# Two masks amid attention units, the up projection's low parts on VectorE, and another order of the first loads

### Which function is being tuned?

```python
scores = jnp.einsum('bthd,bsd->bths', qi, ki_all) * IDX_DIM ** -0.5
index = jnp.einsum('bth,bths->bts', wi, jax.nn.relu(scores))
index = jnp.where(visible[None], index, -jnp.inf)
_, sel = lax.top_k(index, topk)                  # 256 of up to 1024 keys
...
logits = jnp.einsum('bthd,btkhd->bthk', q, k_sel) * HEAD_DIM ** -0.5 + bias
p = jax.nn.softmax(logits, axis=-1)
...
mix = jnp.concatenate([rw_out, att_out], axis=-1) @ w_out
x = layer_norm(DEEPNORM_ALPHA * x + mix, ln1_g, ln1_b)
up = x @ ffn_w_up                                # 1024 -> 2 x 2816
conv = sum(padded[:, j:j + T] * ffn_conv_w[j] for j in range(CONV_W)) + ffn_conv_b
h = jax.nn.silu(conv) * u_lin
x = layer_norm(DEEPNORM_ALPHA * x + h @ ffn_w_down, ln2_g, ln2_b)
```

### Which lines change?

At the start, the lookup tables come in two transfers instead of eight and the token columns in eight instead of four. The first slab's low part is made by VectorE in two halves, straight from the unscaled slab; ScalarE evicts every second bias tile. The masks of the last two query blocks (896 and 1024 keys) are not written after the selection but in five steps each, amid attention units 9 to 13 and 15 to 19, into other scratch space. In the up projection VectorE makes all low parts, the third token sum and the low part of the third slab; GpSimd keeps two small copies for each tile.

```diff
+MASK_STEPS = {**{9 + n: (6, n) for n in range(5)}, **{15 + n: (7, n) for n in range(5)}}
+BIAS_BY = ("dve", "act")
...
             load_slab(0)
-            for g in range(4):
-                sp.dma_start(RB[...], i["rb"]).then_inc(lookup_in, 16)
-                sp.dma_start(OHT[...], i["oht"]).then_inc(lookup_in, 16)
-            for q in range(4):
-                sp.dma_start(XF[:, 2 * q:2 * q + 2, :], i["xt"][:, 2 * q:2 * q + 2, :]).then_inc(x_in[q], 16)
+            sp.dma_start(words(RB0, 2 * H), four_times(i["rb"], 2 * H)).then_inc(lookup_in, 16)
+            sp.dma_start(OHT, four_times(i["oht"], 3 * P)).then_inc(lookup_in, 16)
+            for k in range(KT):
+                sp.dma_start(XF[:, k, :], i["xt"][:, k, :]).then_inc(x_in[k], 16)
...
# ScalarE
-            split(0)
-            for q in range(4):
-                act.wait_ge(x_in[q], 16)
-                act.activation(XH[:, 2 * q:2 * q + 2, :], XF[:, 2 * q:2 * q + 2, :], ACT.Copy, scale=XS).then_inc(x_hi, 1)
+            act.wait_ge(slab_in[0], 16)
+            act.activation(WH[0]..., STG[0], ACT.Copy, scale=WSC).then_inc(slab_hi, 1)
+            for k in range(KT):
+                if k == 1:
+                    for h in range(1, H, 2):
+                        b = wait_job(act, ("bias", h))
+                        act.activation(BST[:, h, :], b[:, 0:3 * P], ACT.Copy).then_inc(freed["act"], 1)
+                act.wait_ge(x_in[k], 16)
+                act.activation(XH[:, k, :], XF[:, k, :], ACT.Copy, scale=XS).then_inc(x_hi, 1)
...
# VectorE, start
+            first_slab_low(0)
-            for h in range(H):
+            for h in range(0, H, 2):
                 b = wait_job(dve, ("bias", h))
                 dve.tensor_copy(BST[:, h, :], b[:, 0:3 * P]).then_inc(freed["dve"], 1)
-            for q in range(4): ...
+            for k in range(KT):
+                if k == 2:
+                    first_slab_low(1)
+                dve.wait_ge(x_hi, k + 1)
+                dve.scalar_tensor_tensor(XL[:, k, :], XF[:, k, :], XS, XH[:, k, :], ALU.mult, ALU.subtract).then_inc(x_lo, 1)
...
# VectorE, masks
+            late_masks = {j for j, n in MASK_STEPS.values()}
+            for k in (TQ - 2, *range(TQ - 2)):
+                if k + 2 not in late_masks:
+                    for n in range(5):
+                        mask(k, n, RWTMP)
+            dve.sem_inc(mask_ready, 2)
...
+                if kind == "av" and u in MASK_STEPS:
+                    j, n = MASK_STEPS[u]
+                    mask(j - 2, n, MASKTMP)
+                    if n == 4:
+                        dve.sem_inc(mask_ready, 1)
...
# VectorE, up projection
+            dve.scalar_tensor_tensor(WL[w % NRING]..., STG[w % NSTAGE], WSC, WH[w % NRING]..., ALU.mult, ALU.subtract).then_inc(slab_lo, 1)
...
                 if f == 0:
                     token_lo(0, 0, 1)
                     up_sums(UP_PLAIN)
+                    dve.wait_ge(tf_ready, 2)
+                    token_sum(2, ((TF[1], quarter(XH, 0, 0)), (quarter(XL, 0, 0), ALU.subtract)))
+                    up_lo(UP_PLAIN)
+                    token_lo(2, 2, 2)
                 if f == 1:
-                    token_lo(1, 1, 2)
+                    token_lo(1, 1, 3)
...
                     up_sums(UP_PLAIN + 1)
+                    token_lo(3, 0, 4)
+                if f == 2:
+                    up_lo(UP_PLAIN + 1)
...
                 up_conv(f)
+                if f + 2 < FT:
+                    up_lo(f + 2)
...
# GpSimd, up projection
-            split(SL_UP + 2)
-            ... third token sum (three operations) and its low part
             for f in range(FT):
                 ...
-                if 0 < f < FT - 2:
-                    up_lo(f + 2)
```

More of the change, by code:

```diff
@@ L176, in plan_banks @@
     for h in range(H):
-        b.add(("bias", h), "dve")
+        b.add(("bias", h), BIAS_BY[h % 2])
     cols(SL_QI)
@@ L556, in step_kernel @@
         WIS = const(1)
+        RB0 = cursor[0]
         RB = const(2, H)
@@ L614, in step_kernel @@
         consts_in = sem("consts_in")
-        tables_in, lookup_in = sem("tables_in"), sem("lookup_in")
-        x_in = [sem(f"x_in{q}") for q in range(4)]
+        tables_in, lookup_in, first_low = sem("tables_in"), sem("lookup_in"), sem("first_low")
+        x_in = [sem(f"x_in{k}") for k in range(KT)]
         x_hi, x_lo = sem("x_hi"), sem("x_lo")
@@ L1877, in step_kernel @@
         hd = nc.dram_tensor("hd", [HSPILL, P, TOK], F32, kind="Internal").ap()
-        h_out, tp_chain = sem("h_out"), sem("tp_chain")
+        h_out = sem("h_out")
         h_in = [sem(f"h_in{q}") for q in range(3)]
-        tf_ready, t3f_ready, t_hi, t3_hi, t_lo, t3_lo = (sem(n) for n in ("tf_ready", "t3f_ready", "t_hi", "t3_hi", "t_lo", "t3_lo"))
+        tf_ready, t_hi, t_lo = (sem(n) for n in ("tf_ready", "t_hi", "t_lo"))
         part_filled, part_read, q_ready, c22_ready = (sem(n) for n in ("part_filled", "part_read", "q_ready", "c22_ready"))
@@ L2001, in up_products @@
                         pe.wait_ge(slab_lo, SL_UP + f + 1)
[L2002 to L2005, removed]
+                    if i == 0 and c in (1, 3, 5):
+                        pe.wait_ge(t_lo, (2, 3, 4)[c // 2])
                     for n in range(2):
@@ L2108, in late_scalar @@
                                    b.rearrange("p (k t) -> p k t", k=4)[:, :, 0:tn], ACT.Copy, scale=XS).then_inc(x1_hi, 1)
-            split(SL_UP + 2)
+            w = SL_UP + 2
+            act.wait_ge(slab_in[w % NSTAGE], 16 * (w // NSTAGE + 1))
+            slab_free(act, w - NRING)
+            act.activation(WH[w % NRING].rearrange("p a b -> p (a b)"), STG[w % NSTAGE], ACT.Copy, scale=WSC).then_inc(slab_hi, 1)
+            act.sem_inc(slab_scaled, 1)
             def token_hi(q):
-                act.wait_ge(t3f_ready if q == 2 else tf_ready, 1 if q == 2 else (1, 2, None, 3)[q])
-                act.activation(TH[q], TF[(0, 1, 2, 0)[q]], ACT.Copy).then_inc(t3_hi if q == 2 else t_hi, 1)
+                act.wait_ge(tf_ready, (1, 2, 3, 4)[q])
+                act.activation(TH[q], TF[(0, 1, 2, 0)[q]], ACT.Copy).then_inc(t_hi, 1)
             def up_scale(f):
@@ L2158, in late_scalar @@
                     token_hi(0)
+                if f == 1:
                     token_hi(1)
-                    token_hi(2)
                 if f == 2:
@@ L2171, in late_scalar @@
                     up_scale(UP_PLAIN)
+                    token_hi(2)
+                    up_hi(UP_PLAIN)
                 if f == 1:
-                    up_hi(UP_PLAIN)
                     up_scale(UP_PLAIN + 1)
@@ L2293, in up_sums, with up_lo @@
                 dve.sem_inc(sums_ready, 1)
+            def up_lo(f):
+                for g, (c0, c1) in enumerate(UP_GROUPS):
+                    if g < 3:
+                        dve.wait_ge(uw_hi, 3 * (f - UP_PLAIN) + g + 1)
+                    else:
+                        dve.wait_ge(slab_hi, SL_UP + f + 1)
+                    s = slice(512 * c0, 512 * c1)
+                    dve.scalar_tensor_tensor(UWL[f % 2][:, s], up_source(f, g), 1.0, UWH[f % 2][:, s], ALU.mult,
+                                             ALU.subtract).then_inc(uw_lo if g < 3 else slab_lo, 1)
             def up_conv(f):
@@ L2312, in late_vector @@
             token_sum(1, ((quarter(XH, 1, 1), TF[0]), (quarter(XL, 1, 1), ALU.add)))
+            w = SL_UP + 2
+            dve.wait_ge(slab_lo, w)
+            dve.wait_ge(slab_hi, w + 1)
+            dve.scalar_tensor_tensor(WL[w % NRING].rearrange("p a b -> p (a b)"), STG[w % NSTAGE], WSC,
+                                     WH[w % NRING].rearrange("p a b -> p (a b)"), ALU.mult, ALU.subtract).then_inc(slab_lo, 1)
             for f in range(UP_PLAIN):
@@ L2338, in late_vector @@
                     up_sums(UP_PLAIN)
+                    dve.wait_ge(tf_ready, 2)
+                    token_sum(2, ((TF[1], quarter(XH, 0, 0)), (quarter(XL, 0, 0), ALU.subtract)))
+                    up_lo(UP_PLAIN)
+                    token_lo(2, 2, 2)
                 if f == 1:
-                    token_lo(1, 1, 2)
-                    dve.wait_ge(t_lo, 2)
+                    token_lo(1, 1, 3)
+                    dve.wait_ge(t_lo, 3)
                     token_sum(0, ((quarter(XH, 1, 0), TF[1]), (quarter(XL, 1, 0), ALU.add)))
-                    token_lo(3, 0, 3)
                     up_sums(UP_PLAIN + 1)
+                    token_lo(3, 0, 4)
+                if f == 2:
+                    up_lo(UP_PLAIN + 1)
             def up_h(f):
@@ L2431, in late_gpsimd @@
             split(SL_UP + 1)
[L2432 to L2448, removed]
             for f in range(FT):
@@ L2457, in late_gpsimd @@
                 pool.tensor_copy(CN[:, f, 2:].rearrange("p (b x) -> p b x", x=2), sampled_up(u, NT, 2)).then_inc(cn_ready, 1)
-                if f == 0:
-                    pool.wait_ge(t3_hi, 1)
-                    pool.tensor_tensor(THL[2], TF[2], TH[2], ALU.subtract).then_inc(t3_lo, 1)
-                if 0 < f < FT - 2:
```

(70 more changed lines are left out.)

8 lines of the change are left out of this document (1 added, 7 removed).

### What did one profiled run look like?

How to read it: one execution, slowest core, us unless ns; L and a number is a source line. 1 busy time by engine, 2 the same in 40 slices (tenths; PEclk the granted TensorE clock), 3 DMA queues, 4 the chain that set the end, 5 groups by cost and what they waited for, 6 DMA issues and landing times.

```text
span 1684.4 us, 41519 instructions
## 1 busy us (share of the span) xinstructions
PE 1551.6 (92%) x17667; PEld 1206.1 (72%) x17667; DVE 1180.4 (70%) x2371; ACT 734.9 (44%) x1282; POOL 504.5 (30%) x270
## 2 busy tenths in 40 slices
PE   6899999979998787999879998599999999999998
PEld 4576666654677566676657875488888888888887
DVE  3699999995768655777632788799999997200046
ACT  4733222114678546566553233455555554322110
POOL 3332111003220211112122025566556664221100
PEclk9999999988999788889889999799999999999999
DMA  8123121343530203000104210111222222921001
GB/s 303 48 76 127 51 85 57 102 137 104 170 85 22 69 12 118 22 22 23 54 20 174 88 67 1 50 51 51 89 77 90 77 89 76 349 76 51 26 29 76
DMA packets 53417, 138.84 MB, mean 82 GB/s; under 512 B 17650, under 2 KB 24562, under 8 KB 45394
## 3 DMA queue, kind: packets, MB, share of 16 engines
q1 hardware_dynamic: 52146, 135.13, 23.6%
q0 software_dynamic: 1088, 1.05, 0.2%
HBM read 106.44 MB, written 29.72 MB: 81 GB/s over the span
## 4 chain that ended last, share of the span: by engine, by line
PE 65%; DVE 26%; ACT 4%; issue 3%; SPq 2%; DMA 1%; DVEq 0%; ACTq 0%
PE bank L2602 61%; DVE arena L3006 12%; PE bank L2765 2%; DVE arena L2966 1%; PE bank L1073 1%; DVE arena L3026 1%; DVE arena L2272 1%; DVE arena L2275 1%; PE bank L1018 1%; DVE arena L3042 1%; SPq L966 1%; DVE arena L3024 1%; DVE arena L3027 1%; DVE arena L2300 0%; DVE arena L3020 0%
## 5 line engine op out<-in xcount | busy, mean ns | idle before, releaser
L2602 PE MATMUL bank<-arena 64*64 64x64 f32 (+11 forms) x16960 | 1466.9, 281 | 113.9 <-DVE arena L2329 21.2
L2602 PEld LDWEIGHTS bank<-arena 128*128 128x128 f16 (+7 forms) x16960 | 1128.5, 123 | 451.5 <-issue 134.8
L3118 POOL TENSOR_TENSOR arena<-arena 128x2048 f16<-128x2048 f32 x34 | 140.4, 4131 | 462.0 <-ACT arena L2808 449.5
L2447 POOL TENSOR_TENSOR arena<-arena 128x1024 f16<-128x1024 f32 x76 | 202.8, 2697 | 89.6 <-ACT arena L2129 89.6
L3006 DVE TENSOR_SCALAR_CACHE_REDUCE arena<-arena 128x384 bf16<-128x384 f32 (+6 forms) x231 | 196.9, 916 | 1.2
L2807 ACT ACTIVATE arena<-arena 128x2048 f16<-128x2048 f32 x34 | 64.8, 1905 | 162.4 <-PE bank L2602 135.5
L1824 POOL TENSOR_TENSOR arena<-arena 128x512 f32<-128x512 f32 x40 | 54.5, 1371 | 261.3 <-PE bank L2602 129.0
L2824 ACT ACTIVATE arena<-bank 128x352 f32<-128x352 f32 x72 | 33.2, 462 | 188.5 <-PE bank L2602 188.5
L3145 POOL TENSOR_TENSOR arena<-arena 128x512 f32<-128x512 f32 (+1 forms) x32 | 38.4, 1204 | 193.5 <-DVE arena L3075 109.9
L2402 DVE COPY arena<-bank 128x256 f32<-128x256 f32 x4 | 1.7, 425 | 121.5 <-PE bank L2602 121.5
L2186 ACT ACTIVATE arena<-bank 128x264 f32<-128x264 f32 x114 | 43.7, 390 | 83.3 <-PE bank L2602 83.3
(11 more groups left out here) (292 smaller groups left out, 1495.6 us busy)
## 6 DMA issues: line engine op xcount, KB each, us to landing
arena<-slabs SPq DMA_DIRECT2D x53, 1024.0 KB, 4.9
arena<-kcache SPq DMA_DIRECT2D x32, 256.0 KB, 3.0
arena<-vcache SPq DMA_DIRECT2D x32, 256.0 KB, 3.0
prw<-arena SPq DMA_DIRECT2D x42, 176.0 KB, 1.9
hd<-arena SPq DMA_DIRECT2D x11, 528.0 KB, 2.7
arena<-xt SPq DMA_DIRECT2D x4, 1056.0 KB, 8.6
x1d<-arena SPq DMA_DIRECT2D x8, 512.0 KB, 2.6
arena<-x1d SPq DMA_DIRECT2D x1, 4096.0 KB, 19.1
```

The lines of the kernel that those rows point to most:

```text
L2447: pool.tensor_tensor(UWL[f % 2][:, s], up_source(f, g), UWH[f % 2][:, s], ALU.subtract).then_inc(uw_lo if g < 3 else slab_lo, 1)
L2602: return nc.tensor.matmul(out, lhsT, rhs, start=start, stop=stop, skip_group_check=True)
L3118: pool.tensor_tensor(WL[r].rearrange("p a b -> p (a b)"), STG[s], WH[r].rearrange("p a b -> p (a b)"), ALU.subtract).then_inc(slab_lo, 1)
```

### How fast was the old version?

| | |
|---|---|
| median of 3 runs | 1686.72 us (1684.39 to 1686.95) |
| the profiled execution's own time | 1686.14 us |
| its span | 1684.4 us |
| TensorE busy | 1551.6 us (92%) |
| VectorE busy | 1180.4 us (70%) |
| ScalarE busy | 734.9 us (44%) |
| GpSimd busy | 504.5 us (30%) |
| mean granted TensorE clock | 0.954 |
| TensorE / VectorE busy from 420 to 450 us (attention) | 27.46 / 23.42 us |
| TensorE / VectorE busy from 1034 to 1077 us (entry of the up projection) | 23.96 / 35.51 us |
| TensorE / VectorE busy from 1165 to 1260 us (steady up tiles) | 95.00 / 89.60 us |

### What happened to the run time?

Faster: a run takes 0.81% less time than it did.

| | before | after |
|---|---|---|
| time, median | 1686.84 us (4 runs, 1684.39 to 1689.89) | 1673.76 us (4 runs, 1671.32 to 1673.78) |
| ratio to before, 95% interval | | 0.9919 [0.9901, 0.9937] |
| profiled execution: own time, span | 1686.14, 1684.4 us | 1671.32, 1669.7 us |
| mean granted clock of TensorE | 0.954 | 0.958 |

What follows compares the result with a forecast made beforehand. The prediction took the start as bound by data, TensorE as waiting for VectorE at the selection's end and the up projection's entry; 4.3 + 7.4 - 4 + 9 = 17 us gave 1670 us, range 1659 to 1682.

Steps and rivals of the forecast that it cites:

- an earlier start: Kernel start: halved token copies give a first column product at about 12.6 us, so index scores and selection come 4.3 us earlier.
- a gap of TensorE: Selection's end: TensorE stands 9.38 us while VectorE builds masks; moving two masks wins 7.4 us, about 2 us stay.
- masks that come back amid attention: Attention units: ten moved mask operations return; 4 us exposed, the rest hidden behind TensorE and the cached values.
- the entry of the up projection: Up projection's entry: without GpSimd beside it VectorE is 20 to 25 us shorter, inherited work costs about 14; 9 us go.
- The rival forecast, 1692 us: Whole kernel: VectorE itself is the limit, so inherited low parts and all 12 us of masks land; slower, chance 0.04.
- In the steady tiles TensorE is already full: no change: Up projection's steady tiles, after its entry: TensorE is already full, so the change brings no gain there.

### Why the total came out as forecast, and which of its steps did not

The forecast was 1670 us; 1673.76 was measured, 13.1 us less than before by the medians. It summed four terms: 4.3 us from an earlier start, 7.4 from a gap of TensorE, less 4 us for masks that come back amid attention, and 9 from the entry of the up projection, 17 in all. The entry carried the result, for the reason forecast. The start and the cost of the masks were mis-sized, and in the trace a gain that nobody forecast made up for a part of it: that the total came so near is in part luck.

**The main cause: in the up projection's entry VectorE's operations are no longer lengthened by GpSimd's beside them.** The entry is the stretch from the first product of the up projection to the product that waits longest for VectorE. Forecast: 20 to 25 us less of VectorE's time by taking GpSimd away, some 14 us of inherited work, 9 us net. Measured: the entry went from 79.3 to 68.6 us, 10.7 gained. VectorE's operations had lost 24.9 us there to GpSimd's company (the excess over 2.36 us of each 2112-column addition and low part, the same for the smaller ones), it took over 13.5 us of work (the low part of the third slab, the third token sum with its low part, the low parts of one tile), and its busy time fell from 70.33 to 58.60. Two runs show it from both sides. With the up projection's work alone put back on GpSimd the kernel took 1684.85 us, 11.1 more, and an entry of 79.4 us. With the changed kernel left as it is and seven additions put on GpSimd that nobody waits for, it took 1699.86, 26.1 us more: VectorE's addition of 2.36 us took 6.23 while GpSimd worked, and 2.36 again when it did not. The up projection's part of the change alone, in the kernel before, gave an entry of 68.6 us and 7.4 us of time, with an interval of 4 to 11. The Trainium skill ("SBUF — State Buffer", section "Who interferes with whom") says that a VectorE instruction with two inputs in SBUF contends with a GpSimd instruction that reads SBUF, over shared ports that are an exclusive lock; the 2.36 and 6.23 us agree with it.

**The rival forecast, 1692 us, fell for the same reason.** It held that VectorE itself is the limit, so that the low parts it inherits and all 12 us of the moved masks land on the path. VectorE is the limit of the entry, but its time there got shorter by taking work from GpSimd. On the masks the rival was nearer than the forecast, as is told below.

**"In the steady tiles TensorE is already full: no change" held.** VectorE lost 18 of 234 us in a stretch of 260, and TensorE was busy for 260.00 in both.

**The start's 4.3 us were the step that failed most.** They came from an estimated first product at 12.6 us; it began at 16.17, against 16.97 before. The estimate halved the copies of the tokens and took the rest to be there. But that product waits for a low part that VectorE makes behind the evictions of the bias tiles, and these wait for the lookup tables. The tables in two transfers landed at 9.66 us, where in eight they landed at 7.85. So the evictions, though shared with ScalarE, ended at 14.86 us where they had ended at 14.56, and what was gained is that the low part behind them covers one tile instead of two (1.2 us for 2.3).

In this trace the end of the columns came 3.1 us earlier (48.55 for 51.67), as the products ran without a break from the first. Four other kernels with the new start ended them at 48.61 to 51.59 us, so that gain is not the start's by itself. Of the 3.1 us two thirds were lost again over the index scores, where the granted clock was 0.81 and 0.72 from 52 to 60 and from 60 to 72 us, instead of 1.00. That is not settled as an effect of the new start either: two kernels with the same start showed 1.00 in both stretches, and one with the old start 1.00 and 0.72. With the old start put back the time was 1671.97 us, no difference from 1673.76 that the runs can tell.

**The gap at the selection's end was right, the cost of the masks was not.** The gap was to give 7.4 of its 9.38 us; it gave 8.2 (1.21 us remain). The masks' return was put at 4 us, with the rest hidden behind TensorE and the cached values. It took the whole lead: 10.3 us at 412 us were none at 465.82 (465.36 before), and 6.4 of them went over the first mask. Then 2.8 us came back, as the kernel before waits 2.75 us for the cached values there and the changed one does not; this much was hidden. Another 1.6 went at 508.53 us, where 42 products took 5.73 us instead of 4.09, at a granted clock of 0.69 instead of 1.00. The ten operations cost 17.8 us amid the units where they had cost 12.3 ahead of them: an operation over 896 keys that had taken

```profile
359.51 1.15 DVE L3043 SCALAR_TENSOR_TENSOR arena<-arena 128x896 f32<-128x896 f32 x1
```

took 2.19 us. An addition of the mask biases on GpSimd began 0.03 us ahead of it, and the same company may have lengthened it; no run took it away there. So inside attention the move netted nothing against the kernel before (0.3 us lost), and 0.8 us against the changed kernel with all masks ahead of attention, where 3.4 were forecast. That kernel took 1678.24 us, 4.5 more, in intervals that overlap; by the traces 1.3 of the 4.5 lie ahead of attention and 2.6 behind it, where the two kernels are the same code. With the mask steps four and three units later, where VectorE is less full, the waits they add shrank to 1.00 us at most and the time was 1669.81, again in overlapping intervals.

By the trace the 14.7 us between the two spans are 1.0 ahead of attention, a loss of 0.3 in it, 3.6 between attention and the up projection, 10.7 in the entry and a loss of 0.3 after it. The 3.6 are the gain that nobody forecast: nothing was edited there. In that stage the five kernels with masks amid the units gained 3.2 to 6.1 us on the kernel before, and the two with all masks ahead of attention 1.0 to 1.2; whether the place of the masks does this, and how, no run shows.

### What carries over to other kernels?

Where VectorE is the limit, count as part of its load what runs on GpSimd beside it: if both work on operands in SBUF, handing VectorE's work to GpSimd can lengthen the path, and taking it back can shorten it. Look for it in the groups by line and shape: one operation of one shape whose mean (here 4.71 us) lies well above its duration with GpSimd idle (2.36 us); a few idle additions on GpSimd price the company of a stage. Work moved out of a gap can be paid again in full where it lands, as the masks were here. So look for a place where the engine has room, and cost the work by the durations in that company, not by those it had alone.

### What did the runs show of the hardware that was not expected?

A table load in two transfers that bring the same rows four times each landed later than in eight, behind the same slab: 9.66 against 7.85 us in the two traces, and 9.66 to 10.20 us in all five with the two transfers against 7.70 to 7.85 in the three with eight. Which of their properties costs the 2 us wasn't tried apart.

A GpSimd addition of 128x2112 that takes 4.17 us where it begins first, and a VectorE one of 2.36, both took 6.2 to 6.3 us as long as each had the other beside it. Even a copy of 16 columns on VectorE took 4.16 us in the kernel before, and 4.14 beside the added additions, where it takes 0.17 with GpSimd idle.

TensorE's granted clock at the same place differs between traces by more than these edits explain: the first block of 82 products of attention took 12.86 us before, 12.16 with the change, and 7.92 with the masks four and three units later, though the last two began attention behind the same wait of 1.21 us. From 373 to 377 us the granted clock was 0.50, the lower of its two levels (1.2 GHz), in the changed kernel, and 1.00 (2.4 GHz) with the later masks. What sets it there is open. Differences of a few us in single stages are therefore not read as effects of an edit unless other kernels with the same edit show them, as the entry's 68.6 us did in five.
